# Expert loops of a mixture-of-experts decoder written out, with a slot table in HBM and the last expert's rows added by a TensorE product

### What is the reference?

```python
def _swiglu(h, w_gate, w_up, w_down):
    return (jax.nn.silu(h @ w_gate) * (h @ w_up)) @ w_down

def _moe(h, w_router, w_gate, w_up, w_down):
    ...
    logits = (t @ w_router).astype(jnp.float32)
    top_val, top_idx = lax.top_k(logits, TOP_K)
    weights = jax.nn.softmax(top_val, axis=-1)
    gates = jnp.sum(jax.nn.one_hot(top_idx, N_EXPERTS, dtype=jnp.float32) * weights[..., None], axis=1)
    y = jnp.zeros((b * s_len, d), jnp.float32)
    for e in range(N_EXPERTS):
        y = y + gates[:, e:e + 1] * _swiglu(t, w_gate[e], w_up[e], w_down[e]).astype(jnp.float32)
    return y.reshape(b, s_len, d).astype(h.dtype)
...
            x = x + _moe(h, w_router[l // 2], w_exp_gate[l // 2], w_exp_up[l // 2], w_exp_down[l // 2])
    return _rmsnorm(x, g_final)
```

### What does the change do?

- The loops over the experts are written out on PE, ACT, DVE and POOL; SP keeps its loop. Counts of semaphores become constants.
- Activations, their turned parts and the PSUM bank of the turn exist twice and alternate; so do the split tokens (`xgTs`). The next expert's rows are turned before chunk 8 and split behind chunks 9 and 10, straight from PSUM.
- The sixth down chunk is cut in two halves with the last activation's turn between them; its product on DVE comes after three of four units, its parts after the first unit of the last chunk.
- One half of an expert's output is evicted after the first chunk of the next expert, the other after one more unit.
- Norm, router: x itself is turned for the router, the rstd is applied to the logits; the rows with norm and gain are made on DVE (`token_rows`). Expert 0's tokens come from 16 products with a selection matrix (`first_tokens`) instead of a gather.
- The list of slots is a table in HBM (`slot_rows`): cleared at the start, filled by four indirect DMAs of POOL, each of which is waited for, and read back once (`slot_table`). x is written to `xy_rows` by three DMAs from the ACT queue instead of POOL's.
- Expert 7 isn't scattered: x is read back after expert 6's scatter, and a product of a selection matrix with the output adds expert 7 (`add_last`).
- SP decides on the second round after the store.

The core of the diff:

```diff
-TURN_AT = 3 * EX_STEPS - 7
+TURN_AT = 8
+SPLIT_DOWN = 2
+LAST_ITEM = EXPERTS - 1
...
+            def slot_table():
+
+                pool.wait_ge(slots_done, 1)
+                pool.wait_ge(empty_out, 16 * ROUNDS)
+                for n in range(2 * TILES):
+                    j, t = divmod(n, TILES)
+                    pool.indirect_dma_start(slots_d, bass.IndirectOffsetOnAxis(ap=slot_i[:, j, t:t + 1], axis=0),
+                                            facts[:, j, t, :], None).then_inc(slots_out, 16)
+                    pool.wait_ge(slots_out, 16 * (n + 1))
+                for r in range(ROUNDS):
+                    pool.dma_start(meta[:, r, :, :].rearrange("p e k -> p (e k)"),
+                                   slots_d.rearrange("(r p e) k -> r p (e k)", r=ROUNDS, p=P)[r]).then_inc(meta_in, 16)
+                pool.wait_ge(meta_in, 16 * ROUNDS)
+
...
                 norm(2 * l + 1)
             token_rows()
-            pool.wait_ge(logit_ps, 1)
-            pool.dma_start(g_fin, w["g_final"].partition_broadcast(P)).then_inc(gfin_in, 16)
+            slot_table()
             pool.wait_ge(hn_out, 16 * TILES)
-            pool.wait_ge(xy_out, 16 * (TILES + 1))
-            pool.sem_inc(eo_free, 1)
-            expert_items(0)
+            for i in range(LAST_ITEM):
+                gather(i + 1)
+                if i == 0:
+                    pool.wait_ge(xy_out, 16 * (TILES + 1))
+                scatter(i)
...
+            def put_out(i, h):
+
+                if h == 0:
+                    act.wait_ge(unit_done, (i + 1) * EX_UNITS + FF_UNITS)
+                    act.wait_ge(meta_in, 16 * ROUNDS)
+                    if i == LAST_ITEM + 1:
+                        act.wait_ge(stored, 16 * TILES)
+                    elif scatters_before(i):
+                        act.wait_ge(scattered, 16 * scatters_before(i))
+                act.activation(ex_out[:, xcols(h)], ps[:, 2 + h, :], ACT.Copy, scale=gate_of(i)).then_inc(eo_done, 1)
+
...
+                last = first + EXPERTS - 1
+                for i in range(first, last + 1):
                     for c in range(1, EX_CHUNKS):
-                        expert_chunk(i, c)
+                        if c == 1 and i > first:
+                            expert_chunk(i, c, 0, 1)
+                            put_out(i - 1, 1)
+                            expert_chunk(i, c, 1, 4)
+                        elif c == EX_CHUNKS - 1:
+                            expert_chunk(i, c, 0, 1)
+                            act_high(i * EX_STEPS + EX_STEPS - 1)
+                            expert_chunk(i, c, 1, 4)
+                        else:
...
+            def token_rows(t):
+
+                dve.wait_ge(grow_in, 16)
+                dve.wait_ge(rstd_done, TILES * 3 + t + 1)
+                dve.scalar_tensor_tensor(hn[:, t, :], x[:, t, :], rstd[:, 3, t:t + 1], g_row[:, :],
+                                         ALU.mult, ALU.mult).then_inc(hn_done, 1)
+
+            def route_tile(t):
+
+                dve.wait_ge(logit_ps, t + 1)
+                dve.wait_ge(rstd_done, TILES * 3 + t + 1)
+                link(dve.tensor_scalar(logits[:, t, :], ps[:, t, 0:EXPERTS], rstd[:, 3, t:t + 1], None,
+                                       ALU.mult))
+                link(dve.max(top[:, t, :], logits[:, t, :]))
+                dve.tensor_tensor(route[:, 0, t:t + 1], top[:, t, 1:2], top[:, t, 0:1], ALU.subtract).then_inc(top_done, 1)
+                link(dve.max_index(top_i[:, t, :], top[:, t, :], logits[:, t, :]))
+                link(dve.tensor_copy(top_f[:, t, :], top_i[:, t, :]))
+                for j in range(2):
+                    ins = dve.tensor_scalar(hot[:, j, t, :], cst("iota8"), top_f[:, t, j:j + 1], None, ALU.is_equal)
+                link(ins)
+                dve.tensor_tensor(chosen[:, t, :], hot[:, 0, t, :], hot[:, 1, t, :], ALU.add).then_inc(chosen_done, 1)
+
...
+            def act_times(n):
+
+                i, j = divmod(n, EX_STEPS)
+                dve.wait_ge(silu_done, n + 1)
+                dve.wait_ge(unit_done, i * EX_UNITS + FF_UNITS + 4 * EX_POS[("u", j)] + 4)
+                dve.tensor_tensor(ex_act[n % 2], ex_act[n % 2], ps[:, 1, :], ALU.mult).then_inc(act_done, 1)
+
+            def act_low(n):
+
+                dve.wait_ge(acth_done, n + 1)
+                low(ex_actTs[n % 2][:, 1], ps[:, 4 + n % 2, :].rearrange("p (q n) -> p q n", q=4),
+                    ex_actTs[n % 2][:, 0], actl_done)
+
+            def token_low(i):
+
+                dve.wait_ge(xgh_done, i + 1)
+                low(xgTs[i % 2][:, 1], xg_bank(), xgTs[i % 2][:, 0], xgT_done)
 
...
-                            gathered(i + (first // EXPERTS + 2))
-                    token_low(i + (first // EXPERTS + 2))
-                    expert_chunk(i, EX_CHUNKS)
+                        now = dict((what, i * EX_STEPS + j) for what, j in after.get(c, ()) if what != "silu")
+                        if c == EX_CHUNKS - 1:
+                            expert_chunk(i, c, 0, 1)
+                            act_low(i * EX_STEPS + EX_STEPS - 1)
+                            expert_chunk(i, c, 1, 4)
+                            continue
+                        expert_chunk(i, c, 0, 3)
+                        if "act" in now:
+                            act_times(now["act"])
+                        expert_chunk(i, c, 3, 4)
+                        if "parts" in now:
+                            act_low(now["parts"])
+                        if c == TURN_AT + 2 and i < last:
+                            token_low(i + 1)
+                        if c == TURN_AT and i == LAST_ITEM:
+                            back_rows()
+                    if i < last:
+                        expert_chunk(i, EX_CHUNKS)
+
+            def add_last():
+
+                dve.wait_ge(unit_done, EXPERTS * EX_UNITS + FF_UNITS)
+                dve.wait_ge(scattered, 16 * LAST_ITEM)
+                dve.tensor_scalar(ex_out[:, xcols(1)], ps[:, 3, :], gate_of(LAST_ITEM), None, ALU.mult).then_inc(eo_done, 1)
+                for t in range(TILES):
+                    dve.wait_ge(x_back[t], 16)
+                    for h in range(2):
+                        dve.wait_ge(back_ps, 2 * t + h + 1)
+                        ins = dve.tensor_tensor(x[:, t, xcols(h)], x[:, t, xcols(h)], ps[:, 4 * t + h, :], ALU.add)
+                    ins.then_inc(x_done, 1)
...
+            def first_tokens():
+
+                pe.wait_ge(hn_done, 2 * TILES)
+                pe.wait_ge(sel_done, TILES)
+                for c in range(KC):
                     for t in range(TILES):
-                        ins = pe.matmul(dst, sel[:, e, t, :], facts[:, t, r * EXPERTS + e, :],
+                        ins = pe.matmul(xg_bank()[:, c, :], hn[:, t, c * P:(c + 1) * P], sel[:, t, :],
                                         start=(t == 0), stop=(t == TILES - 1))
-                    if e in (0, EXPERTS - 1):
-                        ins.then_inc(meta_ps, 1)
-
-            def turn_tokens(n):
-                pe.wait_ge(xg_in, n * 16)
-                if not isinstance(n, int) or n > 1:
-                    pe.wait_ge(xg_done, n - 1)
+                ins.then_inc(xg_ps, 1)
+                pe.matmul(ps[:, 2, 0:EXPERTS], ones, chosen[:, 0, :], start=True, stop=False)
+                pe.matmul(ps[:, 2, 0:EXPERTS], ones, chosen[:, 1, :], start=False, stop=True).then_inc(count_ps, 1)
+
+            def turn_tokens(i):
+                pe.wait_ge(xg_in, i * 16)
+                pe.wait_ge(xgT_done, i)
                 for c in range(KC):
-                    ins = pe.transpose(ps[:, 6 + c // 4, (c % 4) * SLOTS:(c % 4 + 1) * SLOTS],
-                                       xg[:, c * P:(c + 1) * P], ident)
+                    ins = pe.transpose(xg_bank()[:, c, :], xg[:, c * P:(c + 1) * P], ident)
...
-                            down(s)
+                        if c == TURN_AT and i < last:
+                            turn_tokens(i + 1)
+                        if kind == "d" and s == EX_STEPS - 2:
+                            down(i, s, range(0, SPLIT_DOWN))
+                            turn(i * EX_STEPS + EX_STEPS - 1)
+                            down(i, s, range(SPLIT_DOWN, 4))
+                        elif kind == "d":
+                            down(i, s, range(4))
                         else:
-                            product(kind, s)
+                            product(i, kind, s)
                         for what, j in after.get(c, ()):
...
+            def add_last():
+
+                pe.wait_ge(back_done, TILES)
+                pe.wait_ge(eo_done, 2 * EXPERTS)
+                for t in range(TILES):
+                    for h in range(2):
+                        pe.matmul(ps[:, 4 * t + h, :], sel[:, t, :], ex_out[:, xcols(h)],
+                                  start=True, stop=True).then_inc(back_ps, 1)
 
...
-    nc = _bacc.Bacc("TRN2", target_bir_lowering=False, num_devices=1)
```

(42 more changed lines are left out.)

460 lines of the change are left out of this document (204 added, 256 removed).

### Where does the old version spend its time?

The page is one execution under the profiler, slowest core; times in us unless marked ns, Lnnn a source line. Parts: engine busy times, 40 slices in busy tenths (PEclk is TensorE's granted clock), DMA queues, the critical chain, the costliest instruction groups (busy, mean ns, idle before and its releaser), DMA issues.

```text
span 1545.5 us, 19758 instructions
## 1 busy us (share of the span) xinstructions
PE 1460.7 (95%) x6909; PEld 1151.4 (74%) x6909; DVE 1136.6 (74%) x1228; ACT 979.0 (63%) x1176; POOL 64.3 (4%) x82
## 2 busy tenths in 40 slices
PE   7999899999999699999999999999999999999993
PEld 4555799995555488778878878878877877887883
DVE  3543554553543589989989989989989988998995
ACT  1422544441422278778788788788778878878874
POOL 0200000000200100000000000000000000000001
PEclk9999899999999699999999999999999999999997
DMA  9820644353620779999999999999999999999952
GB/s 323 305 81 29 218 172 156 126 191 126 218 76 34 272 272 375 366 327 393 366 338 396 373 332 393 377 321 396 391 340 373 390 367 326 392 373 338 394 223 69
DMA packets 188239, 437.69 MB, mean 283 GB/s; under 512 B 7678, under 2 KB 14372, under 8 KB 188196
## 3 DMA queue, kind: packets, MB, share of 16 engines
q1 hardware_dynamic: 184884, 425.06, 74.5%
q0 software_dynamic: 3312, 12.06, 3.0%
HBM read 429.24 MB, written 7.86 MB: 283 GB/s over the span
## 4 chain that ended last, share of the span: by engine, by line
PE 90%; DVE 3%; ACT 2%; DMA 2%; issue 2%; POOL 0%; SPq 0%; ACTq 0%; POOLq 0%; DVEq 0%
PE ps L1585 70%; PE ps L1386 10%; PE ps L1400 3%; PE ps L1688 1%; DVE split L1136 1%; PE ps L1455 1%; PE ps L1420 1%; ACT split L817 1%; DMA xy_rows<-x 1%; PE ps L1436 1%; PE ps L1658 1%; DMA ring<-in_w_in 0%; PE ps L1648 0%; DVE wideT L1087 0%; DMA xy_rows<-hn,rows_out 0%
## 5 line engine op out<-in xcount | busy, mean ns | idle before, releaser
L1136 DVE TENSOR_TENSOR split<-ring,split 128x1024 fp32r<-128x1024 f32 x742 | 893.6, 1223 | 186.7 <-ACT split L806 85.0
L817 ACT ACTIVATE split<-ring 128x1024 fp32r<-128x1024 f32 x676 | 712.1, 1060 | 190.2 <-PE ps L1585 190.1
L1585 PE MATMUL ps<-split,hTs 128*128 128x512 f32 x2688 | 630.9, 393 | 8.4 <-DVE split L1136 4.6
L1585 PEld LDWEIGHTS ps<-split,hTs 128*128 128x128 f32 x2688 | 501.5, 189 | 117.5 <-DVE split L1136 10.5
L1585 PE MATMUL ps<-split,acts 128*128 128x512 f32 x1608 | 378.9, 392 | 22.7 <-DVE acts L1136 22.7
L1585 PEld LDWEIGHTS ps<-split,acts 128*128 128x128 f32 x1608 | 302.9, 189 | 87.6 <-DVE split L1136 23.1
L1386 PE MATMUL ps<-ring,hT 128*128 128x512 f32 (+2 forms) x384 | 150.9, 550 | 1.5 <-DMA ring<-in_w_in 1.3
L1585 PE MATMUL ps<-hTs,split 128*128 128x256 f32 x1056 | 129.8, 286 | 2.2 <-DVE hTs L1136 2.2
L1585 PEld LDWEIGHTS ps<-hTs,split 128*128 128x128 f32 x1056 | 129.5, 195 | 2.9 <-DVE hTs L1136 2.6
L806 ACT ACTIVATE split<-ring 128x1024 fp32r<-128x1024 f32 x66 | 69.4, 1057 | 92.0 <-PE ps L1585 92.0
L1386 PEld LDWEIGHTS ps<-ring,hT 128*128 128x128 f32 x384 | 72.4, 192 | 69.5 <-issue 65.5
(11 more groups left out here) (184 smaller groups left out, 639.9 us busy)
## 6 DMA issues: line engine op xcount, KB each, us to landing
ring<-in_w_exp_gate SPq DMA_DIRECT2D x57, 2048.0 KB, 9.0
ring<-in_w_exp_up SPq DMA_DIRECT2D x56, 2048.0 KB, 9.5
ring<-in_w_exp_down SPq DMA_DIRECT2D x56, 2048.0 KB, 8.9
ring<-in_w_in SPq DMA_DIRECT2D x8, 2048.0 KB, 9.4
ring<-in_w_ffn_gate SPq DMA_DIRECT2D x5, 2048.0 KB, 7.8
ring<-in_w_ffn_up SPq DMA_DIRECT2D x5, 2048.0 KB, 9.3
ring<-in_w_ffn_down SPq DMA_DIRECT2D x5, 2048.0 KB, 7.5
ring<-in_w_out SPq DMA_DIRECT2D x4, 2048.0 KB, 11.9
```

The lines of the kernel that those rows point to most:

```text
L817: act.activation(ex_unit(v)[0], ex_part(c, u), ACT.Copy).then_inc(hi_done, 1)
L1136: dve.tensor_tensor(dst, src, high.bitcast(F32), ALU.subtract).then_inc(signal, 1)
L1585: ins = pe.matmul(dst, a[ia], b[ib], start=(first and i == 0), stop=(last and i == 2))
```

### How long did it take before?

| | us |
|---|---|
| median of three runs | 1549.65 (1548.68 to 1552.32) |
| profiled execution, its own time | 1547.34 |
| its span | 1545.5 |

### Faster or slower?

Run time went down by 3.7%.

The kernel after takes 1492.05 us (median of 4 runs, 1491.63 to 1493.51) against 1550.48 us of the kernel before, run beside it (4 runs, 1548.68 to 1552.32): ratio 0.9625, interval 0.9608 to 0.9641. The forecast was 1496.3 with 1488 to 1512. The profiled execution took 1492.25 us, its span is 1490.5, 55.0 less than before.

The account below looks back on a forecast made before the run. TensorE, busy 95%, was taken to bound the experts, losing 4.05 us per pass, with serial chains before and behind. Terms -34.7 - 11.4 - 8.3 + 1.1 = -53.3 gave 1494.0 us profiled, 1496.3 median; range 1488 to 1512.

Parts of the forecast that it names:

- The last turn: Before each expert's last down chunk: TensorE's 2.65 us wait for the activations' low part goes, eight times.
- The loop edge: Between experts: table loads gone and the eviction cut save 7 x (4.05 - 2.65) = 9.8 us.
- Clock drops: At two of eight expert edges: the clock drop behind the idle 2.65 goes, 2.8 us together.
- cold start: First 72 expert products: 2.9 us lost at a low clock; its going counted only in the good bound.
- Router and first tokens: From last mixer addition to first expert product: turning x and 16 gathering products bring -11.4 us, bounds -13 and -8.
- Slot table: Writes, read-back and gather for expert 1, hidden by expert 0: ready 574.5, needed 575; cost 0, bounds 0 and +12.
- Rival (b): Slot table comes 5 to 12 us late with a cold clock behind: 1501 to 1510 us; chance 0.14.
- Tail: Last product to span's end: TensorE adds expert 7, 12.9 us against 21.2, so -8.3; bounds -9.1 and -4.8.
- Start: Program start: POOL loads a 512 KB gain row and writes the empty table; +0.7 us, range 0 to 1.3.
- (a): Rival in the expert stage: DMA becomes the bound, at a 368 GB/s ceiling; 1508 to 1528 us; chance 0.10.
- (c): Rival at the expert edge: VectorE late for activation 6, the 2.65 us wait stays, +21, 1517 us; chance 0.08.
- (d): Rival in the expert stage: loading the written-out code makes it slower than before, 1568 us; chance 0.04.

Follow-up runs that it names:

- turn_late: Kernel after with the old last-activation order: turned behind all of down chunk 5, product behind four units, parts behind the last chunk's units; 1526.22 us, ratio 0.9855.
- after_twin: Kernel after, unchanged, run again on one chip beside a repeat of late_gain; 1493.77 us, the repeat 1490.19 us.
- late_gain: Kernel after with the gain row's load moved from the program's start to behind the first layer's mixer and norms; 1489.76 us, ratio 0.9608.
- two_products: Kernel after with the product of low-order tokens or activations and high-order weights left out of the experts' three products; 1444.33 us, ratio 0.9314.
- turn_after: Kernel after with each expert's last activation turned behind the whole of down chunk 5 instead of between its halves; 1508.31 us, ratio 0.974.
- slots_thrice: Kernel after with each of the slot table's four indirect writes done three times, same content; 1516.44 us, ratio 0.9777.

### Why was the prediction right, step by step?

The sum is nearer than its terms. Forecast was 53.3 us less for the profiled execution, measured are 55.0, but the start, the second stretch, the experts and the tail came 2.9 us worse together, and the router and the first 72 products 4.6 better: part of the closeness is luck. The 2.3 us that were added for the median did not come (median 1492.05, profiled execution 1492.25); they are more than half of the 4.25 us between forecast and median.

*The last turn (8 times 2.65).* Right, in mechanism and walk: the after trace has the five times of the walk within 0.4 us, and turn_late brings the wait back at 2.62.

*The loop edge (7 times 1.40).* The size was right; half of the reason was not. I had named table loads and the eviction in one block. The runs give the loads 1.15 and the cut of the eviction nothing; 0.25 stay open.

*Clock drops (2.8) and cold start (0, bound -2.9).* The drops went with the wait, the clock is 1.00 from the second expert on; turn_late brings them back with it. The cold start mostly went too in the profiled execution (16.83 instead of 19.27) and I had it only as the good bound. In after_twin the same 72 products take 18.44 behind first tokens of 6.75, in the kernel after 16.83 behind 5.46: what the first tokens gain by an early clock the first products gain too, and it changes from one execution to the next. As a term it should have stood at half its size.

*Router and first tokens (-11.4, measured -13.5).* The selection is ready 11.3 us after the last mixer addition, as forecast (520.6 less 509.3). The mis-sized term is the 16 products: 7.0 us at half clock, measured 5.46, since the clock rose while they ran (the window 523 to 525 of the kernel after shows 0.71, the next 1.00); the rest is 0.5 of handovers, 0.3 of it a slip of the sum (517.6 and 7.0 are 524.6, not 524.9). after_twin, with 6.75, comes to -12.0. This term is read from the two chains alone; no run puts the old router back.

*Slot table (0).* The value held, the margin did not: the chain ended 16 us before its need, not at 574.5 against 575. I had priced writes of 12 bytes with rows of 4 KB, 6.2 us to landing plus 1.6; the median in the after trace is 4.3 to landing, and from first write to gather it is 24.7 instead of 41. Two of the four writes ran while the weights paused, so part of the margin belongs to the moment and not to the size. Rival (b) with 0.14 was given too much. The doubled landing time, by which this term was at +25, did not come: the small indirect writes land sooner than the 4 KB ones (4.3 against 10.3 us for the scatters of the same trace). The Trainium skill's rule ("DMA: Bandwidth & Descriptors", Specifications) is on the size for line rate and not on a landing time. The trace agrees with it: 128 rows of 12 bytes in 4.3 us are a far lower rate than 128 rows of 4 KB in 10.3.

*Tail (-8.3 and +0.4 for SP, measured -7.6).* The adding product, the norm and GpSimd's short form came as forecast or a little better (the final rows end 9.1 us after the last product, forecast 9.8). But from there to the end it is 4.5 us against 3.1: the store lands in 3.2 instead of 2.6, and the remaining 0.8 fits SP's decision, which now follows the store; that was not tried alone. The step "store as before" is what failed, by 1.4, of which 0.4 stood in the term for SP.

*Start (+0.7, bound 1.3, measured +2.25).* In proportion the step that was worst sized, and outside its bound. I took the row's share of the DMA engines' time, 512 KB at 395 GB/s; the late_gain pairs show the weights' landing later by 1.3 to 2.1 for it, from that share to more than it, and the first product later by 1.5 to 2.1.

*Rivals.* (a) fell: a ceiling of 368 GB/s does not exist here, two_products ran 800 us at 391. It was near, though: the kernel after uses 381. The Trainium skill gives a core that streams alone some 425 GB/s ("HBM Reference", Specifications (TRN2)), and 358 as the HBM side's bound ("DMA: Bandwidth & Descriptors", Where 436 GB/s comes from); the trace lies between the two, and above the second. By that bound the prediction's own numbers (126 us an expert, 7.5 more than 118.5, eight times) give some 1556, not 1550. (c) fell with the walk. (d) fell: the chain has no issue gaps in the expert stage, TensorE is busy 118.60 of 118.60 us.

### What carries over to other kernels?

Price a wait on TensorE with the clock that may fall behind it: in turn_late a wait of 2.62 us cost 4.40, while in turn_after one of 1.46 left the clock at 1.00 and cost 1.77. A transfer put at the start of a program is paid in the landing of the first weights, and can cost more than its share of bandwidth (1.5 to 2.1 us here against 1.3); put it behind the first stage. When one engine is at 100% of a stage, take a third of its work away and look what bounds next before tuning on: here the weights leave 2.4 us of 118.6.

### What did the runs show of the hardware that I had not expected?

The same wait can cost two prices in one execution: in turn_late, behind some 2.6 us of idle time, the clock stayed at 1.00 once, and at the other seven edges it fell (windows of 0.86 and 0.71 at the second). Small indirect writes that are waited for one by one cost 5.8 to 7.9 us each while the weights stream and 2.4 to 2.5 while they pause. 12-byte rows land sooner than 4 KB rows: medians of 4.3 against 10.3 us in the kernel after, 5.6 against 10.2 in slots_thrice. The DMA share does not tell a bound: it is 1.03 in the kernel after, where TensorE never waits for weights, and 1.04 in two_products, where the weights are the bound, with 10 GB/s more.
